# Hybrid encoder layer on eight cores: own buffers for the x tiles, a new order of loads, prompt work ahead of the keys

## The chip, the cores and the metric

One Trainium2 chip, one program on all eight of its cores, no communication between them. The time is in device microseconds of the slowest core. The kernel before took 395.83 us (median of three runs, 394.44 to 395.9). Its profiled execution took 394.65 us.

## The reference

One layer for two groups: 512 prompt tokens and 1024 sample tokens of 1024 channels, float32, with shared weights.

```python
mod = (silu(c) @ w_ada + b_ada)                      # 6 x 1024 per sequence: shift1, scale1, gate1, shift2, scale2, gate2
h = rmsnorm(x, g_attn) * (1 + scale1) + shift1
u, q, k, v = split(h @ w_in)                         # 512 columns each
q, k = rmsnorm per head of 64
f_out = Re(fft2(u over positions and the 128 channels of a group)) @ w_fmix
a_out = attention in a window of 8 rows x 16 columns of the token grid, with relative bias
x = x + gate1 * (concat(rmsnorm(f_out), rmsnorm(a_out)) @ w_o)
h2 = rmsnorm(x, g_ffn) * (1 + scale2) + shift2
x + gate2 * ((silu(h2 @ w_gate) * (h2 @ w_up)) @ w_down)
```

## The kernel before, in words

Each core owns 8 of the 64 grid columns: 192 tokens (OWN). For attention it needs a window of 24 columns, 576 tokens (KEYS). The DFT over positions runs over all tokens, so each core reads all twelve x tiles (128 tokens x 1024 channels, 512 KB each): eight of the sample group (t = 0 to 7), four of the prompt group (8 to 11). Every float32 product is made from parts: a high part (`hi`) and the rest (`lo`); ScalarE makes the high part of a tile, VectorE (in part GpSimd) the low part, and TensorE runs hi x hi, hi x lo, lo x hi.

The stages, in the order in which TensorE runs them before the change:

1. `dft_sample(t)` (line 1015) for t = 0 to 7: 24 matmuls each. It waits for the tile's table scaled by 1/rms (`ts_hi`, `ts_lo`) and for x's parts. From the second tile on it waits for all three first, then runs k outside and the three passes inside. `dft_prompt(t)` (line 1034) for the prompt tiles uses x unsplit.
2. `ada_unit(a)` (line 991), a = 0 to 23: the product silu(c) @ w_ada, in three groups of eight; each unit is one 1 MB load and four matmuls. Group 0 gives shift1 and scale1, group 1 gate1 and shift2, group 2 scale2 and gate2. `turn_mod(g)` (line 1006) turns a finished group, and VectorE's `mods(g)` adds b_ada.
3. `turn_window(k)` (line 1042), k = 0 to 7: turns the 576 window tokens of channel tile k, scaled by 1/rms, by a product with a diagonal matrix. ScalarE applies coef1 and shift1 (`m1`), VectorE splits the result into `h`. For k < 4 (EARLY) ScalarE copies the turned tile out first.
4. `keys(j)` (line 1082), j = 0 to 3, each with a weight unit of 512 KB. The two last windows are turned inside `keys(0)`. After `keys(0)` come the prompt tiles 10 and 11 and `maps` (the channel DFT times w_fmix). Then `key_sums(j - 1)` (line 1076), the squares of the keys summed per head, and two ada units (ADA_STEP). ScalarE's `root_k` (line 534) takes the root of the sums.
5. `values(j)` (line 1140), two ada units, `query_sums(j - 1)`, and the query tile `wide(UQ[j])`, four times.
6. `scores`, `fourier_u`, `attend` and so on (from line 1172), the output map, gate, up and down.

Order is written out by hand: an engine runs its instructions in program order, and waits are on semaphores. All loads but four are issued by SyncE in one queue (from line 363), each behind the wait for its buffer. What matters of these waits:

```python
def load_x(t):
    after(sp, x_used, x_free(t))
def load_ada(a):
    if a >= ADA_OWN + ADA_RING:
        sp.wait_ge(ada_used, a - 1)
    elif a >= ADA_GROUP:
        sp.wait_ge(*((x_used, 6) if a == ADA_GROUP else (window_turned, KT)))
```

There are ten buffers for twelve x tiles (X_BUF, line 64): tiles 6 and 7 go where tiles 3 and 4 were. So the load of tile 6 waits until the DFT of tile 3 is done, and everything that stands behind it in SyncE's queue waits too. Ada units 0 to 9 have a buffer of their own; units 10 to 23 share two (the ring), so the load of unit a waits until unit a - 2 is used. GpSimd issues the four loads of attention's masks and biases (2.2 MB) when sixteen ada units are used (line 447).

In the profile, line 1002 is an ada unit, 1010 `turn_mod`, 1029 `dft_sample`, 1038 `dft_prompt`, 1052 `turn_window`, 1079 `key_sums`, 1097 `keys`, 1121 `query_sums`, 1131 `maps`, 1155 `values`, 1105 and 1107 a `wide` product, 1182 `scores`. A float32 matmul that isn't split stands as two records, so one ada unit is "x8" and one prompt tile "x16".

## Time and profile before

| | us |
|---|---|
| median of three runs | 395.83 |
| profiled execution | 394.65 |
| its slowest core, span (core 0) | 392.9 |
| its fastest core, span (core 2) | 383.0 |
| TensorE busy (core 0) | 364.2 (93%) |
| VectorE busy (core 0) | 262.7 (67%) |
| ScalarE busy (core 0) | 212.8 (54%) |

The span runs from a core's first to its last instruction; the profiled execution is 1.75 us longer than the longest span. TensorE is at work in nearly all of the span, so what can be gained or lost is in its waits and in its clock. Its records give a start and a duration; in a stream of matmuls the starts, not the durations, tell the pace. The load engines moved 84.63 MB at a mean of 215 GB/s, and are busy almost without a break in the first 60 us.

### The profile page before, as it was taken

What the parts mean: (1) busy time and instruction counts of PE and PEld (TensorE: products, weight loads), DVE (VectorE), ACT (ScalarE), POOL (GpSimd) and SP (SyncE); (2) the same over time, 40 slices, a digit from 0 to 9 for tenths busy, and PEclk for the clock granted to TensorE, in tenths of its full rate; (3) what the DMA queues carried; (4) which work ended last, traced back from release to release, by engine and by line L of the source; (5) the groups of instructions that cost most, each with busy time, mean ns of one, the idle gap of its engine ahead of it and who ended that gap; (6) DMA issues with size and microseconds to landing.
All of it is one profiled execution on the core that took longest, in us unless ns stands there. A gap on an engine that the chain in (4) does not pass through costs nothing.

```text
span 392.9 us, 6156 instructions; the slowest of 8 cores (383.0 to 392.9 us)
## 1 busy us (share of the span) xinstructions
PE 364.2 (93%) x2404; PEld 323.2 (82%) x2404; DVE 262.7 (67%) x464; ACT 212.8 (54%) x406; POOL 67.2 (17%) x55
## 2 busy tenths in 40 slices
PE   0996999899996999999999969999999999999996
PEld 0993678777773777698889859999999999999996
DVE  2853309526874364385445998999999999799622
ACT  5752349533530232566787666876777776485400
POOL 0000000086020740004402000422222222000000
PEclk9999899999997999999999998999999999999999
DMA  7979995897789688413252732777666777639500
GB/s 215 315 242 283 357 326 208 247 309 273 269 255 314 251 321 280 148 55 108 106 217 77 264 142 93 231 238 224 235 218 234 234 223 226 226 101 352 168 12 20
DMA packets 21053, 84.63 MB, mean 215 GB/s; under 512 B 2448, under 2 KB 4128, under 8 KB 17824
## 3 DMA queue, kind: packets, MB, share of 16 engines
q1 hardware_dynamic: 20688, 81.98, 62.9%
q0 software_dynamic: 336, 2.26, 1.9%
q8 instruction: 19, 0.31, 0.3%
q14 instruction: 10, 0.08, 0.1%
HBM read 83.44 MB, written 0.79 MB: 214 GB/s over the span
## 4 chain that ended last, share of the span: by engine, by line
PE 72%; DMA 12%; DVE 9%; ACT 5%; issue 1%; SPq 1%; DVEq 0%
PE bank L1105 28%; PE bank L1107 11%; DMA x_raw<-in_x_tok 6%; PE bank L1097 5%; PE bank L1155 5%; PE bank L1002 4%; PE bank L1195 4%; DMA ada<-in_w_ada 3%; PE bank L1029 2%; DMA w_raw<-in_weights 2%; PE bank L1052 2%; DVE w_lo L714 2%; PE bank L1182 2%; PE bank L1104 2%; PE bank L1223 2%; ACT m L522 1%
## 5 line engine op out<-in xcount | busy, mean ns | idle before, releaser
L1105 PE MATMUL bank<-h,w_hi 128*128 128x388 f32 (+1 forms) x384 | 114.4, 369 | 0.1
L714 DVE TENSOR_TENSOR w_lo<-w_raw,w_hi 128x1024 fp32r<-128x1024 f32 x75 | 90.0, 1231 | 25.5 <-ACT w_hi L469 25.5
L469 ACT ACTIVATE w_hi<-w_raw 128x1024 fp32r<-128x1024 f32 x90 | 90.7, 1048 | 13.6 <-DMA w_raw<-in_weights 13.6
L1107 PE MATMUL bank<-h,w_lo 128*128 128x194 f32 (+1 forms) x336 | 86.2, 256 | 0.0
L1105 PEld LDWEIGHTS bank<-h,w_hi 128*128 128x128 f32 x384 | 71.2, 194 | 2.0 <-issue 1.7
L1107 PEld LDWEIGHTS bank<-h,w_lo 128*128 128x128 f32 x336 | 66.0, 196 | 0.0
L462 POOL TENSOR_TENSOR w_lo<-w_raw,w_hi 128x1024 fp32r<-128x1024 f32 x15 | 37.4, 2498 | 147.4 <-ACT w_hi L469 147.4
L1105 PE MATMUL bank<-act_hl,w_hi 128*128 128x384 f32 x176 | 50.0, 358 | 0.0
L1107 PE MATMUL bank<-act_hl,w_lo 128*128 128x192 f32 x168 | 42.1, 250 | 0.0
L1105 PEld LDWEIGHTS bank<-act_hl,w_hi 128*128 128x128 f32 x176 | 32.5, 188 | 0.0
L1107 PEld LDWEIGHTS bank<-act_hl,w_lo 128*128 128x128 f32 x168 | 32.1, 191 | 0.0
L1029 PE MATMUL bank<-ts_hi,x_hi 128*128 128x256 f32 x64 | 18.7, 314 | 14.0 <-DVE ts_hi L759 9.9
L1002 PE MATMUL bank<-ada,silu_pad 128*32 128x512 f32 x192 | 24.9, 623 | 6.7 <-DMA ada<-in_w_ada 3.3
L959 DVE SCALAR_TENSOR_TENSOR a<-gu,sg 128x128 f32<-128x128 f32 (+1 forms) x44 | 27.0, 654 | 0.2 <-ACT sg L689 0.2
L441 POOL TENSOR_SCALAR hf<-hf,coef 128x256 f32<-128x256 f32 (+1 forms) x16 | 13.4, 857 | 78.4 <-DVE hf L347 78.4
L1029 PEld LDWEIGHTS bank<-ts_hi,x_hi 128*128 128x128 f32 x64 | 13.0, 217 | 16.0 <-DVE ts_hi L759 9.9
L1155 PE MATMUL bank<-w_hi,h 128*128 128x512 f32 (+1 forms) x80 | 25.1, 394 | 0.0
L1097 PE MATMUL bank<-h,w_hi 128*128 128x288 f32 x128 | 22.8, 300 | 0.3 <-DVE h L800 0.2
L683 ACT ACTIVATE gu_tmp<-bank 128x388 f32<-128x388 f32 x22 | 10.8, 493 | 21.9 <-PE bank L1105 21.9
L1097 PEld LDWEIGHTS bank<-h,w_hi 128*128 128x128 f32 x128 | 18.7, 189 | 3.2 <-issue 2.9
L491 ACT ACTIVATE x_hi<-x_raw 128x1024 fp32r<-128x1024 f32 x11 | 11.6, 1051 | 16.0 <-DMA x_raw<-in_x_tok 16.0
L1105 PE MATMUL bank<-mix_hl,w_hi 128*128 128x384 f32 x64 | 19.7, 368 | 0.2
(161 smaller groups left out, 653.2 us busy)
## 6 DMA issues: line engine op xcount, KB each, us to landing
w_raw<-in_weights SPq DMA_DIRECT2D x90, 512.0 KB, 4.6
ada<-in_w_ada SPq DMA_DIRECT2D x24, 1024.0 KB, 11.4
x_raw<-in_x_tok SPq DMA_DIRECT2D x12, 512.0 KB, 12.2
nb_s<-in_bias_s POOLq DMA_DIRECT2D x1, 1536.0 KB, 14.9
ts_raw<-in_tab_s SPq DMA_DIRECT2D x1, 768.0 KB, 9.8
own<-in_xt_own SPq DMA_DIRECT2D x1, 768.0 KB, 11.7
y_t<-y SPq DMA_DIRECT2D x8, 96.0 KB, 3.0
nb_p<-in_bias_p POOLq DMA_DIRECT2D x1, 384.0 KB, 18.1
```

The lines of the kernel that those rows point to most:

```text
L441: pool.tensor_scalar(hf[:, k, :, c], hf[:, k, :, c], scalar_of(coef1, k, r), None, ALU.mult).then_inc(hf_scaled, 1)
L462: pool.tensor_tensor(w_lo[s][:], w_raw[s][:], w_hi[s][:].bitcast(F32), ALU.subtract).then_inc(w_ready["pool"], 1)
L469: act.activation(w_hi[s][:], w_raw[s][:], ACT.Copy).then_inc(w_hi_ready, 1)
L714: dve.tensor_tensor(w_lo[s][:], w_raw[s][:], w_hi[s][:].bitcast(F32), ALU.subtract).then_inc(w_ready["dve"], 1)
L959: dve.scalar_tensor_tensor(a32[:, j % 2, c], gu[:, j % 2, 1, c], gu[:, j % 2, 1, OWN + r:OWN + r + 1], sg[:, j % 2, c], ALU.add, ALU.mult) ...
L1002: last = pe.matmul(bank[PAD * q:PAD * q + PAD, ADA_BANK[g]], silu_pad[:, k], ada[a][:, 512 * q:512 * q + 512], start=k == 0, stop=k == KT - 1)
L1029: last = pe.matmul(bank[:, k // 2, 256 * (k % 2):256 * (k % 2) + 256], x[X_BUF[t]][:, 128 * k:128 * k + 128], table[:, t], start=t == 0 an ...
L1097: last = pe.matmul(bank[:, K_BANK[j] + c, 0:KC], a[:, k], h[:, k, i, KC * c:KC * c + KC], start=k == 0 and a is hi and i == 0, stop=k == K ...
L1105: last = pe.matmul(out[:, 0:2 * n], w[0], both, start=start, stop=stop)
L1107: last = pe.matmul(out[:, 0:n], w[1], hi, start=False, stop=False)
L1155: last = pe.matmul(out, h[:, 2 * i + k, a, c], b[:, k], start=i == 0 and k == 0 and e == 0, stop=i == FT - 1 and k == 1 and e == 2)
L1195: last = pe.matmul(bank[:, U_BANK, 0:2 * OWN], a[:, k], b[:, k].rearrange("p c n -> p (c n)"), start=k == 0 and e == 0, stop=k == KT - 1 a ...
```

## The change

- Every x tile has its own buffer; `x_order`, `x_load` and `x_free` are gone, and no x load waits.
- The small conditioning vector is loaded by itself and first; the rest of `vec` goes behind x tile 3. Silu waits for it alone.
- SyncE's order: ada units 0, 1, 2 between the x tiles 4 to 7, then unit 3, the prompt table, tiles 8 and 9, units 4 and 5, tiles 10 and 11, unit 6, weight 0, unit 7, weight 1 and so on.
- `dft_sample` runs its passes outside and k inside for every tile, and waits for each pass's operand at its start.
- One ada unit stands after each of the sample tiles 4 to 7 (before: two after tile 5, one after 6 and 7).
- All four prompt tiles, all eight windows and `maps` come ahead of the keys; EARLY is 6, and VectorE copies windows 6 and 7 out.
- `keys(0)` and `keys(1)` run interleaved over k. Their ada step is one instead of two, so each ada pair moves one step back; the last pair, 22 and 23, stands behind the last query tile.
- `key_sums(j - 1)` stands behind the ada pair, not ahead of it; `turn_mod(1)` moves into `values(1)`, `turn_mod(2)` to step 1 of attention.
- GpSimd waits for h ahead of its scaling of `hf`.

The core of the diff:

```diff
-X_BUF = (0, 1, 2, 3, 4, 5, 3, 4, 8, 9, 6, 7)
-ADA_AFTER = {5: (0, 1), 6: (2,), 7: (3,)}
+ADA_AFTER = {4: (0,), 5: (1,), 6: (2,), 7: (3,)}
-        ADA_STEP = {UK + j: (ADA_GROUP + 2 * j, ADA_GROUP + 2 * j + 1) for j in range(FT)}
-        ADA_STEP |= {UV[j]: (2 * ADA_GROUP + 2 * j, 2 * ADA_GROUP + 2 * j + 1) for j in range(FT)}
+        ADA_STEP = {UK + j: (ADA_GROUP + 2 * j - 2, ADA_GROUP + 2 * j - 1) for j in range(1, FT)}
+        ADA_STEP |= {UV[j]: (ADA_GROUP + 6 + 2 * j, ADA_GROUP + 7 + 2 * j) for j in range(FT)}
+        ADA_STEP[UQ[FT - 1]] = (ADA_UNITS - 2, ADA_UNITS - 1)
-        EARLY = 4
+        EARLY = 6
                 def load_x(t):
-                    after(sp, x_used, x_free(t))
-                    sp.dma_start(x_raw[X_BUF[t]][:], x_tok[t]).then_inc(x_in[X_BUF[t]], 16)
+                    sp.dma_start(x_raw[t][:], x_tok[t]).then_inc(x_in[t], 16)
...
+                sp.dma_start(vec[:, V_C:V_C + 16], vec_t[:, V_C:V_C + 16]).then_inc(c_in, 16)
                 load_x(0)
-                sp.dma_start(vec[:], vec_t).then_inc(vec_in, 16)
...
+                sp.dma_start(vec[:, V_GATTN:NV], vec_t[:, V_GATTN:NV]).then_inc(vec_in, 16)
+                load_x(4)
+                for t in range(5, TS):
+                    load_ada(t - 5)
+                    load_x(t)
+                load_ada(3)
                 sp.dma_start(tp[:], tab_p).then_inc(tp_in, 16)
...
+                load_x(TS)
+                load_x(TS + 1)
+                load_ada(4)
+                load_ada(5)
+                load_x(TS + 2)
+                load_x(TS + 3)
+                load_ada(6)
+                load_w(0)
+                load_ada(7)
+                load_w(1)
+                sp.dma_start(cs[:], dft_c).then_inc(const_in, 16)
+                sp.dma_start(wf[:], w_fmix.rearrange("g c d -> c g d")).then_inc(const_in, 16)
+                load_w(2)
+                load_ada(ADA_GROUP)
+                load_w(3)
                 sp.dma_start(own[:], xt_own).then_inc(own_in, 16)
+                load_ada(ADA_GROUP + 1)
+                load_w(4)
+                load_ada(ADA_GROUP + 2)
+                load_ada(ADA_GROUP + 3)
...
                 for n in range(UU):
                     load_w(RING + n)
-                    if n in ADA_STEP and n > UK:
+                    if n in ADA_STEP:
                         for a in ADA_STEP[n]:
-                            if a + 2 < ADA_UNITS:
+                            if ADA_GROUP + 4 <= a + 2 < ADA_UNITS:
                                 load_ada(a + 2)
...
+                    for i, (x, table, ready) in enumerate(passes):
+                        pe.wait_ge(ready, t + 1)
+                        if i == 0:
+                            pe.wait_ge(*((x_hi_ready, t) if t else (x_first_hi, 1)))
+                        for k in range(KT):
...
                 dft_prompt(0)
+                dft_prompt(1)
...
-                for k in range(EARLY + 2):
+                for k in range(KT):
+                    if k == 4:
+                        dft_prompt(2)
+                        dft_prompt(3)
                     for a in ADA_AT.get(k, ()):
                         ada_unit(a)
-                    turn_window(k)
                     if k == EARLY:
                         pe.wait_ge(gq_ready, 1)
                         turn_mod(0)
-                dft_prompt(1)
+                    turn_window(k)
+
+                pe.wait_ge(const_in, 32)
+                pe.wait_ge(t1_late_ready, 2 * (KT - EARLY))
...
+                for k in range(KT):
+                    pe.wait_ge(h_ready, k + 1)
+                    for j in range(2):
+                        keys(j, k)
+                for j in range(1, FT):
+                    if j > 1:
+                        for k in range(KT):
+                            keys(j, k)
                     for a in ADA_STEP[UK + j]:
                         ada_unit(a)
+                    key_sums(j - 1)
...
                     wide(UQ[j], bank[:, Q_BANK[j]], lambda k, i: h[:, k, i, OWN0:OWN0 + OWN])
+                    for a in ADA_STEP.get(UQ[j], ()):
+                        ada_unit(a)
```

## Rows read from the trace of the kernel before

**Rows 1.** The cores: span and mean granted TensorE clock.
```profile
core 0: 392.9 us, clock 0.982
core 2: 383.0 us, clock 0.994
```
**Rows 2.** TensorE in order of time, core 0: start, us, instructions, idle before.
```profile
54.40 2.10 PE L1002 MATMUL bank<-ada,silu_pad 128*32 128x512 f32 x16
79.50 1.92 PE L1002 MATMUL bank<-ada,silu_pad 128*32 128x512 f32 x16 [2.39 <-ACT hf L345]
107.73 1.92 PE L1002 MATMUL bank<-ada,silu_pad 128*32 128x512 f32 x16
118.51 1.06 PE L1002 MATMUL bank<-ada,silu_pad 128*32 128x512 f32 x8
122.88 1.94 PE L1002 MATMUL bank<-ada,silu_pad 128*32 128x512 f32 x8 [3.30 <-DMA ada<-in_w_ada]
163.75 1.45 PE L1182 MATMUL bank<-kt,qz 128*128 128x384 f32 x4
```
**Rows 3.** The same of core 2.
```profile
52.16 1.06 PE L1002 MATMUL bank<-ada,silu_pad 128*32 128x512 f32 x8 [0.35 <-DMA ada<-in_w_ada]
153.96 1.45 PE L1182 MATMUL bank<-kt,qz 128*128 128x384 f32 x4
```
**Rows 4.** TensorE's waits, core 0: us in total, times, longest us.
```profile
PE bank L1029 <- DVE x_lo L767: 4.1, 2, 3.9
```
**Rows 5.** Core 0 in stretches of 10 us; last columns: PEclk, load engines' share, GB/s.
```profile
0.00:10.00 10.00, 0.05 (x1) 0.06 (x1) 2.58 (x13) 5.34 (x9) 0.69 (x6) 1.00 0.76 213
10.00:20.00 10.00, 9.81 (x68) 9.64 (x69) 8.60 (x19) 7.74 (x15) 0.00 (x0) 1.00 0.98 322
20.00:30.00 10.00, 10.00 (x86) 9.38 (x88) 5.75 (x14) 5.16 (x9) 0.00 (x0) 1.00 0.81 238
40.00:50.00 10.00, 9.03 (x63) 6.83 (x62) 3.08 (x11) 3.75 (x8) 0.00 (x0) 0.83 1.01 358
120.00:130.00 10.00, 7.12 (x28) 5.33 (x29) 2.04 (x3) 0.33 (x1) 0.03 (x1) 0.66 0.99 319
```
**Rows 6.** SyncE's queue, core 0: start and us of the issues.
```profile
23.57 0.33 SPq L366 DMA_DIRECT2D x_raw<-in_x_tok  x1
148.80 1.19 SPq L374 DMA_DIRECT2D ada<-in_w_ada  x2
```
**Rows 7.** Core 2 in one stretch of 10 us, columns as in rows 5.
```profile
20.00:30.00 10.00, 10.00 (x88) 9.22 (x90) 5.16 (x12) 4.86 (x9) 0.00 (x0) 1.00 0.91 305
```
**Rows 8.** The chain that ended last, core 0: start, us, what.
```profile
52.10 2.38 PE bank L1052 x20
81.43 6.58 PE bank L1097 x48
88.01 0.97 PE bank L1079 x4
88.98 1.85 PE bank L1002 x16
138.10 0.52 PE bank L1121 x2
140.91 6.84 PE bank L1155 x30
```
**Rows 9.** ScalarE in order of time around `key_sums(2)`, core 0.
```profile
107.83 0.65 ACT L547 ACTIVATE sqk<-bank 128x576 f32<-128x576 f32 x1 [0.32 <-PE bank L1079]
108.38 0.73 ACT L538 ACTIVATE rk<-bank,eps_t 128x576 f32<-128x576 f32 x1
```
**Rows 10.** Loads of stretches 148.5:149.1, 149.1:150, 119.5:120.3, core 0: last, median us to landing.
```profile
ada<-in_w_ada SPq DMA_DIRECT2D x1, 1024.0 KB, 6.9
ada<-in_w_ada SPq DMA_DIRECT2D x2, 1024.0 KB, 7.8
ada<-in_w_ada SPq DMA_DIRECT2D x1, 1024.0 KB, 12.8
```

More of the change, by code:

```diff
@@ L502, in copy_mod, with copy_window @@
                     act.activation(mrow[:], bank[:, ADA_BANK[g]], ACT.Copy).then_inc(mrow_ready, 1)
[L504 to L510 removed]
+                def copy_window(k):
                     act.wait_ge(window_turned, k + 1)
@@ L583, in _ @@
                         root_q(j - 1)
-                    if j == FT - 1:
-                        copy_mod(2)
+                    if j == 0:
+                        copy_mod(1)
+                    if j == 1:
+                        hi_fourier()
                     act.wait_ge(w_used, UQ[j] + 1)
@@ L591, in _ @@
                 root_q(FT - 1)
+                copy_mod(2)
                 def root_mix(half):
@@ L1016, in dft_sample @@
                     passes = (x_hi, ts_hi, ts_hi_ready), (x_hi, ts_lo, ts_ready), (x_lo, ts_hi, x_ready)
-                    if t:
-                        for _, _, ready in passes:
-                            pe.wait_ge(ready, t + 1)
-                        steps = [(k, i) for k in range(KT) for i in range(3)]
-                    else:
-                        steps = [(k, i) for i in range(3) for k in range(KT)]
-                    for k, i in steps:
-                        x, table, ready = passes[i]
-                        if t == 0 and k == 0:
-                            pe.wait_ge(ready, 1)
-                            if i == 0:
-                                pe.wait_ge(x_first_hi, 1)
-                        last = pe.matmul(bank[:, k // 2, 256 * (k % 2):256 * (k % 2) + 256], x[X_BUF[t]][:, 128 * k:128 * k + 128],
-                                         table[:, t], start=t == 0 and i == 0 and k % 2 == 0, stop=t == TS - 1 and i == 2,
-                                         skip_group_check=True)
+                    for i, (x, table, ready) in enumerate(passes):
[3 more added lines that the diff above has]
+                        for k in range(KT):
+                            last = pe.matmul(bank[:, k // 2, 256 * (k % 2):256 * (k % 2) + 256], x[t][:, 128 * k:128 * k + 128],
+                                             table[:, t], start=t == 0 and i == 0 and k % 2 == 0, stop=t == TS - 1 and i == 2,
+                                             skip_group_check=True)
                     last.then_inc(x_used, 1)
@@ L1045, in turn_window @@
                     b = WINDOW_BANK[k % 2]
-                    if k >= EARLY + 2:
-                        pe.wait_ge(m1_ready, 2 * k - 2)
-                    else:
-                        after(pe, t1_ready, 2 * k - 2)
+                    after(pe, t1_ready, 2 * k - 2)
                     for i, (t, n) in enumerate(WINDOW_TILES):
                         out = bank[:, b, 128 * i:128 * i + n] if t < TS else bank[:, b + 1, 128 * (i - 3):128 * (i - 3) + n]
-                        last = pe.matmul(out, x_raw[X_BUF[t]][:, ch], diag[:, i, 0:n], start=True, stop=True)
+                        last = pe.matmul(out, x_raw[t][:, ch], diag[:, i, 0:n], start=True, stop=True)
                     last.then_inc(window_turned, 1)
@@ L1072, in _ @@
                         turn_mod(0)
-                dft_prompt(1)
+                    turn_window(k)
+                pe.wait_ge(const_in, 32)
+                pe.wait_ge(t1_late_ready, 2 * (KT - EARLY))
+                for half in range(2):
+                    last = pe.matmul(bank[:, MAPS_BANK + half], cs[:, 128 * half:128 * half + 128],
+                                     wf[:].rearrange("p g n -> p (g n)"), start=True, stop=True)
+                last.then_inc(maps_summed, 1)
                 def key_sums(j):
@@ L1121, in query_sums @@
                     pe.matmul(bank[:, Q_BANK[j], 0:OWN], ones_head[:], sqq[:], start=True, stop=True).then_inc(q_summed, 1)
-                for j in range(FT):
-                    keys(j)
-                    if j == 0:
-                        dft_prompt(2)
-                        dft_prompt(3)
-                        pe.wait_ge(const_in, 32)
-                        for half in range(2):
-                            last = pe.matmul(bank[:, MAPS_BANK + half], cs[:, 128 * half:128 * half + 128],
-                                             wf[:].rearrange("p g n -> p (g n)"), start=True, stop=True)
-                        last.then_inc(maps_summed, 1)
-                    if j:
-                        key_sums(j - 1)
+                for k in range(KT):
[6 more added lines that the diff above has]
+                            keys(j, k)
                     for a in ADA_STEP[UK + j]:
                         ada_unit(a)
+                    key_sums(j - 1)
                 def values(i):
@@ L1150, in values @@
                                 key_sums(FT - 1)
+                            if i == 1 and k == 1 and m == 0:
                                 turn_mod(1)
```

178 lines of the change are left out of this document (79 added, 99 removed).

## The prediction

> **What bounds the kernel now.** First read the cores: the spans differ by 10 us, and the time is that of the slowest [rows 1]. Then find where they part. The start of `scores` is a good mark, as all weights of q, k and v and all ada units lie ahead of it: core 0 reaches it at 163.75 [rows 2], core 2 at 153.96 [rows 3]. From the mark to the end core 0 needs 229.15 us and core 2 229.0 us. So the difference is made ahead of the mark, and the change too lies ahead of it. TensorE's waits come next, all of core 0: 4.1 us for x tiles [rows 4], 3.3 us for an ada unit and 2.4 us in front of the first ada pair of the keys [rows 2]. The stretches give the rest [rows 5]: in 20 to 30 us the load engines were busy only 0.81 of the time, since SyncE could not issue x tile 6 before 23.57 [rows 6]; in 40:50 and 120:130 the granted clock fell to 0.83 and 0.66. The level is 1.2 instead of 2.4 GHz while it is down; lost time is about the shortfall of the mean, 1.7 and 3.4 us. Each fall follows one of the long waits.
>
> I measure by three points: A, the landing of ada unit 7; M, the start of `scores`; and the end, M + 229.2. The profiled execution is span + 1.75 us.
>
> **Point A: loads.** Core 2 waited for unit 7 until 52.16 [rows 3]. Core 0 did not: its last two units run from 54.40 to 56.5, so unit 7 had landed by about 55.4 [rows 2]. The load engines stay saturated to that point but for the gap at 20:30. A saturated stretch moves 319 to 358 GB/s (322, 358, 319) [rows 5]; I take 0.32 MB/us, to which two of three are nearest. The new order puts three more loads of 512 KB (tiles 10 and 11, weight 0) ahead of unit 7: 1.57 MB / 0.32 = 4.9 us later. The gap goes, as no x load waits: (1 - 0.81) x 10 = 1.9 us earlier on core 0, 0.9 on core 2, whose share there was 0.91 [rows 7]. A is then 55.4 + 4.9 - 1.9 = 58.4 on core 0 and 52.16 + 4.9 - 0.9 = 56.2 on core 2.
> TensorE gains an early start from the separate conditioning load (below 2 us: silu and a table load no longer stand behind the whole `vec`), and the wait for tile 7 goes. Both are hidden: A is set by bytes. TensorE's own work up to unit 6 ends near 55 us, so it stands idle for 2 to 3 us before A. The three prompt tiles that came later (three of 1.9 us) are done in that shadow, which is the real gain of this part. If the loads were faster, TensorE's 55 us would be the next bound.
> The 40:50 stretch moved 358 GB/s, the two others 319 and 322 [rows 5]. The Trainium skill ("DMA: Bandwidth & Descriptors", section "Where 436 GB/s comes from") puts the limit of reads from HBM at about 358 GB/s per core; by that rule the trace agrees in one stretch of three, and what it would give is rival (b).
>
> **From A to M, TensorE's work in order** (durations: [rows 2, 8]). Unit 7 0.95; windows 4 to 7 4 x 1.19 = 4.75 (2.38 for two); `turn_mod` 0.9; VectorE's copy of window 7, which `maps` waits for, 0.7; `maps` 1.9; until h is ready 0.5; `keys(0)` and `keys(1)` 2 x 6.58 = 13.2 (VectorE makes one k of h in about 1.2 us and TensorE uses it for 1.65, so no wait); ada 8, 9 1.85; sums 0.97. `keys(2)` starts at A + 25.7: core 0 at 84.1, where it was 90.8 before (88.98 + 1.85 [rows 8]). So 6.7 us are won here, but 1.85 of it is an ada pair put off.
> `keys(2)` 6.58, ada pair 1.85, sums 0.97; the same for `keys(3)`: 18.8 together. Sum 44.5.
> Then a new wait. `values(0)` needs the root of `key_sums(2)`. Before, an ada pair of 1.85 us stood between them and covered it; now the pair stands ahead of the sums. The sums end, ScalarE squares (which waits for the same sums) for 0.55 and roots for 0.73: 107.83 + 1.28 = 109.1, 1.5 us past the end of the sums [rows 9]. Bounds 1.2 and 1.6; I take 1.5. Sum 46.0.
> `values(0)` 6.84 + sums 0.97; pair 1.85; query tile 2.3 (138.62 to 140.91 [rows 8]); `values(1)` 6.84 + `turn_mod` 0.9; units 16 and 17 1.9. Sum 67.6.
> Unit 17 is late now as before: it waited 3.3 us on core 0 because GpSimd's 2.2 MB of masks and biases, issued when sixteen units are used, share the engines. That trigger moves with the pairs. Between unit 15 and the need for unit 17 lay 9.9 us before (109.6 to 119.57 [rows 2]) and lie 11.0 now (query tile 2.3, `values(1)` 6.84, `turn_mod` 0.9, unit 16 0.95); landing took 13.2 us (109.6 to 122.8). So the wait shrinks to about 2; bounds 0 and 3.3. I take 1.8 for this one and its echo at the next pair. Sum 69.4.
> Two steps of sums, query tile, `values` and pair: 0.3 + 2.3 + 6.84 + 1.85 = 11.3 each, 11.5 with gaps. Sum 92.4.
> **The last pair** is what I watch most. Units 22 and 23 use the ring: their loads are issued when 20 and 21 are used, right behind one another. Before, `values` and a query tile lay between (9.6 us). Now only sums 0.3 and one query tile 2.3 do, while the load needs 6.9 us for the first and 8.7 for the second (2 x 7.8 - 6.9) [rows 10], issued as at 148.80 [rows 6]. TensorE waits some 3.4 us, runs unit 22, waits 1.3 us, runs unit 23: 9.4 us from the end of unit 21 to M, against 4.5 without a wait. Cost 4.7 us; bounds 3.5 and, with a landing of 12.8 [rows 10], 8. Nothing hides it: `scores(0)` is behind it in TensorE's queue. What it covers is small, the 0.3 us wait for the last squares. Sum 101.8, so M = A + 102.
> The moves of `turn_mod(1)`, `turn_mod(2)`, `copy_mod` and GpSimd's wait cost nothing, because a query tile or 4.2 us of `fourier_u` lies between each and its reader; without that cover each would cost 1 to 2 us. The order of passes in `dft_sample` can't matter where A is set by bytes.
>
> **Clock.** Three waits are like those that preceded a fall: before unit 7 (2 to 3 us), before unit 17 (about 2), before units 22 and 23 (3.4 + 1.3). A wait of 2.39 at 79.5 was followed by none, that of 3.30 by one of 3.4 us lost. I take one fall of 1.7 us per core in the mean, and two on the slowest of eight: bounds 0 and 6.8.
>
> **The sum.** Core 0: M = 58.4 + 102 = 160.4 without a fall, 162.1 with one, 163.8 with two, against 163.75. Core 2: 158.2 to 161.6, against 153.96: slower. So the spread between cores shrinks and the slowest hardly moves. I put the slowest M at 162.8, 1.0 us below the profiled execution: 393.7 on its scale (394.65). The median of the runs shown stands 1.2 us above that execution, so 394.8 beside 395.83. This is within 0.5% (2 us), about what a measurement of this kernel can tell from no change.
>
> **Rivals.**
> (a) Faster: no clock fall on the late cores. For it: core 2 had none (clock 0.994), and 2.39 us of waiting led to none. Against: 3.4 + 1.3 us at the last pair is more than any wait of this kernel between 60 us and the mark. The slowest M is then 160.4: 395.8 - 3.4 = 392.4.
> (b) Faster: loads keep the pace of 40:50, 358 GB/s, to A. The 14.4 MB that land between 10 us and A (16.6 MB in all, less 2.1 in the first 10 us, 213 GB/s [rows 5]) would take 40.3 us instead of 45.0, so A is 4.7 us earlier and TensorE's 55 us bound cuts that to some 3.5. Then 391.5. Against it: two saturated stretches of three at 319 and 322. The limit in the Trainium skill ("DMA: Bandwidth & Descriptors", section named above) is this same pace.
> (c) Slower, one mechanism: the last ada pair. If its loads need 12 us, as at 119.5, the wait is 8 instead of 4.7 and the clock falls for longer (3.4 us lost instead of 1.7): +3.3 + 1.7 on 394.8 gives 399.8; half of that, 397.9, already decides. It decides from a landing of unit 23 about 10.5 us after its issue. For it: eight cores now reach the place within 2 us of each other and load at once; against: landing of 8.7 us with nothing but a weight ahead.
> (d) The change doesn't bring A forward by the gap because SyncE's queue stalls elsewhere (units 8 to 11 still wait for windows): A + 1.9, 396.7, still no change.
>
> **Chances.** The forecast, with (d), 0.45, own range 393.0 to 397.5. (a) 0.22, (b) 0.10, (c) 0.18; 0.05 for something faster that I don't see. Faster by over 0.5% 0.35, within 0.5% 0.45, slower 0.20. The range that should hold 8 in 10: from between (b) and (a), 391.0, to short of the full price of (c), 398.8.
>
> **What would show it.** In the changed kernel's trace: load share near 1.0 in 20:30 and unit 7 landing at 56 to 59 us; `keys(2)` starting near 83 on all cores; 1.5 us idle ahead of the first `values` matmul, released by ScalarE's root; a wait for ada of 1 to 3 us near 122; waits of about 3.4 and 1.3 us for the last two units, near 150 to 157; and M at 159 to 163 on every core, the rest 229 us. Wrong would be: no wait at the last pair (then 3 to 5 us faster), a front that ends well before 56, or a stage behind M that changes by more than 1 us.

## The result, and the profile after

The changed kernel takes 413.42 us (median of four executions, 412.67 to 415.4), the kernel before 395.87 beside it (394.44 to 414.97; one of its four executions took 414.97, and its cores are not on record). The ratio is 1.048, 95% interval 1.037 to 1.059: slower, where 394.8 was forecast. The profiled execution took 412.67.

The cores come first, as in [rows 1]: span and mean granted TensorE clock of the changed kernel.
```profile
core 0: 409.2 us, clock 0.913
core 1: 410.5 us, clock 0.917
core 2: 407.8 us, clock 0.912
core 3: 410.9 us, clock 0.911
core 4: 410.1 us, clock 0.913
core 5: 410.4 us, clock 0.910
core 6: 392.9 us, clock 0.978
core 7: 402.7 us, clock 0.975
```
Six cores have a clock of 0.91, where before had 0.982 and 0.994 [rows 1]. They are whole pairs: 0/1, 2/3, 4/5. The row of tenths of the page (slowest core) says where it is lost, in slices of 10.3 us, counted from 0:
```profile
PE   0999998999899999599999997999999999999996
PEclk9999999888888888578888897999999999999999
```
Not in short dips, as the kernel before had, but in one stretch from slice 7 to 22. Here is its start on core 0 (stretch and length, then busy us of PE, PEld, DVE, ACT, POOL, then PEclk, load share, GB/s), and its end:
```profile
66.00:68.00 2.00, 1.75 (x12) 1.53 (x12) 1.93 (x5) 2.00 (x5) 0.00 (x0) 1.00 1.08 381
68.00:70.00 2.00, 2.00 (x17) 2.00 (x16) 1.97 (x4) 2.00 (x5) 0.00 (x0) 1.00 0.97 305
70.00:72.00 2.00, 2.00 (x17) 2.00 (x16) 1.93 (x4) 2.00 (x4) 0.00 (x0) 1.00 0.98 338
72.00:74.00 2.00, 2.00 (x17) 2.00 (x16) 1.93 (x5) 1.40 (x2) 0.00 (x0) 0.96 1.01 352
74.00:76.00 2.00, 2.00 (x16) 2.00 (x15) 2.00 (x3) 0.00 (x0) 0.00 (x0) 0.81 1.07 340
229.00:231.00 2.00, 2.00 (x15) 2.00 (x14) 1.14 (x3) 1.48 (x4) 1.72 (x1) 0.81 0.28 115
231.00:235.00 4.00, 4.00 (x27) 4.00 (x26) 3.90 (x10) 2.67 (x7) 0.00 (x0) 0.84 0.94 336
```
TensorE, VectorE, ScalarE and the load engines are all nearly full in the 5 us before the clock goes to 0.81, and TensorE has had no wait of much more than 1 us in the 15 us ahead of it. The level stays for some 160 us. That is neither of the two levels of which the prediction spoke (1.2 and 2.4 GHz). The Trainium skill ("TensorE: Matmul & The Clock Gate", section "Part 1: The HAM clock gate") tells of a third level of 13/16, 0.81, which a limiter of peak current sets for a whole die when a third core on it starts dense products. The level agrees. That it takes a whole die does not, in this trace: cores 6 and 7 went through the same stage at 1.00. In core 6's trace:
```profile
68.00:70.00 2.00, 2.00 (x17) 2.00 (x16) 1.94 (x4) 2.00 (x5) 0.00 (x0) 1.00 0.98 295
72.00:74.00 2.00, 2.00 (x17) 2.00 (x16) 1.97 (x3) 0.00 (x0) 0.00 (x0) 1.00 1.03 369
20.00:30.00 10.00, 10.00 (x86) 8.51 (x84) 6.19 (x14) 5.17 (x9) 0.00 (x0) 1.00 1.00 330
```
So core 6 shows what the schedule alone does. TensorE in order of time, core 6 (start, us, instructions, idle before):
```profile
55.22 1.06 PE L1005 MATMUL bank<-ada,silu_pad 128*32 128x512 f32 x8 [1.41 <-DMA ada<-in_w_ada]
79.85 1.24 PE L1082 MATMUL bank<-sqk,ones_head 128*128 128x288 f32 x4
101.91 0.70 PE L1152 MATMUL bank<-w_hi,h 128*128 128x512 f32 x2 [1.42 <-issue]
125.76 1.94 PE L1005 MATMUL bank<-ada,silu_pad 128*32 128x512 f32 x8 [2.64 <-DMA ada<-in_w_ada]
158.15 1.06 PE L1005 MATMUL bank<-ada,silu_pad 128*32 128x512 f32 x8 [2.57 <-DMA ada<-in_w_ada]
160.60 1.94 PE L1005 MATMUL bank<-ada,silu_pad 128*32 128x512 f32 x8 [1.39 <-DMA ada<-in_w_ada]
162.47 1.65 PE L1181 MATMUL bank<-kt,qz 128*128 128x384 f32 x2
```
They answer to [rows 2, 3]: unit 7, the sums ahead of `keys(2)`, `values(0)` behind its new wait, the units 16 and 17, the last pair, and M. On core 0 M is 170.90, 8.4 us later, and from M to the end it needs 238.3 us instead of 230.4: 8.4 + 7.9 = 16.3 us, the whole difference of the spans 409.2 and 392.9. Not all of it is the low level: core 0 began its keys, ahead of the fall, 1.5 us after core 6.
```profile
66.47 0.80 PE L1096 MATMUL bank<-h,w_hi 128*128 128x288 f32 x4 [0.25 <-DVE h L805]
65.00 0.80 PE L1096 MATMUL bank<-h,w_hi 128*128 128x288 f32 x4 [0.25 <-DVE h L805]
```
That leaves 14.8 us. In the five executions of this kernel that have cores of both kinds, the low ones are 12.0 to 15.6 us longer in the mean. That is the price of the low level.

Core 7, at full clock as well, has 402.7. It waits 12.8 us for ada units where core 6 waits 8.4; its worst places are the pair 16, 17 beside the masks and the last pair:
```profile
131.10 1.54 PE L1005 MATMUL bank<-ada,silu_pad 128*32 128x512 f32 x8 [4.38 <-DMA ada<-in_w_ada]
167.84 1.94 PE L1005 MATMUL bank<-ada,silu_pad 128*32 128x512 f32 x8 [4.84 <-DMA ada<-in_w_ada]
172.17 1.65 PE L1181 MATMUL bank<-kt,qz 128*128 128x384 f32 x2
```
Two things are to be explained, then: the long low level, and a schedule that isn't faster even without it.

### The profile page after: what moved, and what is told of

Same layout as the page of the kernel before. It is cut to its first block, busy times and chain, and to the rows that moved or that the text cites. A ratio compares the mean times of both kernels' runs of the same rounds, so it can differ in the third digit from the quotient of the medians.

```text
span 410.9 us, 6165 instructions; the slowest of 8 cores (392.9 to 410.9 us)
## 1 busy us (share of the span) xinstructions
PE 384.3 (94%) x2404; PEld 337.9 (82%) x2404; DVE 262.1 (64%) x468; ACT 214.4 (52%) x410; POOL 71.8 (17%) x55
## 4 chain that ended last, share of the span: by engine, by line
PE 74%; DMA 12%; SPq 7%; DVE 5%; issue 1%; ACT 0%; DVEq 0%; ACTq 0%
PE bank L1105 28%; DMA ada<-in_w_ada 12%; PE bank L1107 11%; PE bank L1096 7%; PE bank L1152 6%; PE bank L1194 5%; PE bank L1005 4%; SPq L350 4%; PE bank L1181 3%; SPq L358 2%; PE bank L1222 2%; DVE w_lo L712 2%; PE bank L1104 2%; PE bank L1082 1%; PE bank L1045 1%
## 5 line engine op out<-in xcount | busy, mean ns | idle before, releaser
L712 DVE TENSOR_TENSOR w_lo<-w_raw,w_hi 128x1024 fp32r<-128x1024 f32 x75 | 101.6, 1386 | 29.4 <-ACT w_hi L460 29.4
L1105 PEld LDWEIGHTS bank<-h,w_hi 128*128 128x128 f32 x384 | 71.6, 195 | 1.0 <-issue 1.0
L453 POOL TENSOR_TENSOR w_lo<-w_raw,w_hi 128x1024 fp32r<-128x1024 f32 x15 | 39.6, 2641 | 151.6 <-ACT w_hi L460 151.6
L1005 PE MATMUL bank<-ada,silu_pad 128*32 128x512 f32 x192 | 28.8, 700 | 6.4 <-DMA ada<-in_w_ada 6.2
L1152 PE MATMUL bank<-w_hi,h 128*128 128x512 f32 (+1 forms) x80 | 28.3, 439 | 1.4 <-issue 1.4
L1096 PE MATMUL bank<-h,w_hi 128*128 128x288 f32 x128 | 24.5, 318 | 0.2 <-DVE h L805 0.2
L1096 PEld LDWEIGHTS bank<-h,w_hi 128*128 128x128 f32 x128 | 20.7, 211 | 1.4 <-DVE h L805 1.1
L1152 PEld LDWEIGHTS bank<-w_hi,h 128*128 128x128 f32 (+1 forms) x80 | 16.2, 206 | 5.7 <-issue 1.9
L1025 PE MATMUL bank<-ts_hi,x_hi 128*128 128x256 f32 x64 | 10.2, 306 | 10.4 <-DVE ts_hi L754 10.4
L1005 PEld LDWEIGHTS bank<-ada,silu_pad 128*32 128x32 f32 x192 | 4.6, 116 | 18.4 <-DMA ada<-in_w_ada 11.5
L1025 PEld LDWEIGHTS bank<-ts_hi,x_hi 128*128 128x128 f32 x64 | 8.9, 207 | 12.9 <-DVE ts_hi L754 12.1
## 6 DMA issues: line engine op xcount, KB each, us to landing
nb_p<-in_bias_p POOLq DMA_DIRECT2D x1, 384.0 KB, 18.0
```

Of the source, the lines that this page charges most:

```text
L453: pool.tensor_tensor(w_lo[s][:], w_raw[s][:], w_hi[s][:].bitcast(F32), ALU.subtract).then_inc(w_ready["pool"], 1)
L712: dve.tensor_tensor(w_lo[s][:], w_raw[s][:], w_hi[s][:].bitcast(F32), ALU.subtract).then_inc(w_ready["dve"], 1)
L1005: last = pe.matmul(bank[PAD * q:PAD * q + PAD, ADA_BANK[g]], silu_pad[:, k], ada[a][:, 512 * q:512 * q + 512], start=k == 0, stop=k == KT - 1)
L1025: last = pe.matmul(bank[:, k // 2, 256 * (k % 2):256 * (k % 2) + 256], x[t][:, 128 * k:128 * k + 128], table[:, t], start=t == 0 and i == ...
L1096: last = pe.matmul(bank[:, K_BANK[j] + c, 0:KC], a[:, k], h[:, k, i, KC * c:KC * c + KC], start=k == 0 and a is hi and i == 0, stop=k == K ...
L1105: last = pe.matmul(out[:, 0:2 * n], w[0], both, start=start, stop=stop)
```

## The experiments

Whether a pair is low is seen in every execution, as its mean clock is recorded: below I call a pair low if it is at 0.94 or less. The changed kernel has 19 of 24 pairs low (six executions with the profiled ones). As this differs from one execution to the next, experiments are read by that count and by the spans of the pairs that are not low, and not by the median alone. The experiments ran on five chips. On four of them the kernel before had 5 of 268 pairs low, on the fifth 5 of 28. Ratios are of like with like; where only some executions of a kernel had a low pair, they are of those without one, called undisturbed.

**1. Where does the low level come from?** Four edits of the changed kernel, on one chip (before there: 396.1 us, 0 of 28 low).

Key tiles 0 and 1 one after the other, so that the first is paced by h:
```diff
-                for k in range(KT):
-                    pe.wait_ge(h_ready, k + 1)
-                    for j in range(2):
+                for j in range(2):
+                    for k in range(KT):
+                        if j == 0:
+                            pe.wait_ge(h_ready, k + 1)
                         keys(j, k)
```


> The changed kernel, with keys(0) and keys(1) one after the other again instead of interleaved over k. The changed kernel's trace shows six of eight cores at a granted clock of 0.81 from 73 us to about 225 us, and the fall comes 6 us into the interleaved keys. Theory D (the dense keys stage draws the clock down): the clock stays at 1.00 past 73 us on most cores and the time is near 395 us. Theory L (everything at once: saturated loads while all engines are busy in 60 to 73 us) and theory F (the front without pauses): the clock still falls to 0.81 and the time is 411 to 416 us.


419.94 us (406.33 to 423.01), 7 of 16 low. The fall at 73 us is gone, and another has come at 142. Core 0 of this kernel:
```profile
70.00:72.00 2.00, 1.86 (x12) 1.63 (x12) 1.93 (x4) 2.00 (x3) 0.00 (x0) 1.00 1.03 369
74.00:76.00 2.00, 2.00 (x17) 2.00 (x16) 2.00 (x3) 1.38 (x3) 0.00 (x0) 1.00 1.02 330
142.00:144.00 2.00, 2.00 (x10) 1.58 (x8) 0.56 (x1) 2.00 (x2) 2.00 (x3) 0.81 0.97 330
```
SyncE holds weight 2 and everything behind it until h is complete (`sp.wait_ge(h_ready, KT)` ahead of `load_w(2)`):


> The changed kernel, but SyncE issues weight 2 and all that is behind it only when h is complete (near 74 us), so that the loads pause from about 60 us on. Theory L: with the load engines idle in 60 to 74 us the clock does not fall, and the time is 395 to 402 us (the held loads cost a few us of waits for ada units 8 to 11). Theory D and theory F: the clock falls as before near 73 us, time 414 to 420 us.


423.55 us (411.75 to 432.78), 7 of 20 low, none in the profiled execution; no core that stayed up has a span below 400.6 us, as the loads are then late. This run alone would have fitted the theory that saturated loads are the cause.

The gap of before in the loads put back (`sp.wait_ge(x_used, t - 2)` ahead of x tiles 6 and 7):


> The changed kernel, but x tiles 6 and 7 are loaded only when tiles 4 and 5 of the DFT are used, as in the kernel before (own buffers kept). This brings the pause of the loads near 20 us back and sets the whole of what follows back by about 2 us. Theory F (a front in which loads and TensorE never pause): the clock stays up on more cores, time near 397 us. Theories L and D: the clock falls to 0.81 at some 75 us, 412 to 417 us.


416.24 us, ratio 1.050 (1.042 to 1.057), 13 of 24 low. In its trace one pair falls, at 75 us, in the same stage. A gap at 20:30 doesn't prevent it.

The ada units where they stood before (called the ring kernel below; copies and turns of `mod` 1 back too):
```diff
-        ADA_STEP = {UK + j: (ADA_GROUP + 2 * j - 2, ADA_GROUP + 2 * j - 1) for j in range(1, FT)}
-        ADA_STEP |= {UV[j]: (ADA_GROUP + 6 + 2 * j, ADA_GROUP + 7 + 2 * j) for j in range(FT)}
-        ADA_STEP[UQ[FT - 1]] = (ADA_UNITS - 2, ADA_UNITS - 1)
+        ADA_STEP = {UK + 1: (8, 9, 10, 11), UK + 2: (12, 13), UK + 3: (14, 15)}
+        ADA_STEP |= {UV[j]: (2 * ADA_GROUP + 2 * j, 2 * ADA_GROUP + 2 * j + 1) for j in range(FT)}
```


> The changed kernel with four ada units behind the first two key tiles, so that each later pair stands where it stood in the kernel before and the last pair again has values(3) between load and use; key_sums stand ahead of the pairs again; turn_mod(1) is back in values(0). My prediction's step on the last pair says 4.7 us of waiting there and 1.4 us ahead of values(0); so the mark M comes 5 to 7 us earlier on a core of full clock. If the fall to 0.81 is fixed by what happens before 73 us, it comes all the same and the time is 405 to 410 us; nothing ahead of 78 us is changed.


403.44 us, ratio 1.018 (1.013 to 1.023), 15 of 16 low. So the new places of the ada units and of the sums cost 10 us (413.4 to 403.4), and do not bring the low level, which comes here without them. The one pair that stayed up has spans of 384.0 and 385.2 us, below any of before's slowest cores.

**2. Are the saturated loads the cause?** Two edits on a chip where before has 5 of 28 low (408.09 us; 394.18 to 396.61 in the executions without one).

All loads of ada units 8 to 23 left out (one buffer is read again and again, so these products are not the reference's), and `own` loaded late:


> The changed kernel with most of its loads beyond 60 us left out: ada units 8 to 23 all read one buffer that is loaded once (so gate1, shift2, scale2 and gate2 are not the reference's), and the block of own tokens is loaded after the last query weight. TensorE, VectorE and ScalarE do the same work, and TensorE loses its waits for ada units. Theory L (the clock falls to 0.81 where saturated loads meet all engines at work): no fall in any core, spans of 380 to 386 us, time 382 to 388. Theory D (dense key matmuls alone draw it down): the fall at 73 us stays on most cores, time 395 to 405.


409.88 us (404.52 to 433.69), 10 of 16 low. Core 2 of this kernel falls in the same stage, at about 69 us, with load engines that are 0.65 busy and then idle (second column from the right), which ends the theory that saturated loads are needed:
```profile
66.00:68.00 2.00, 2.00 (x17) 2.00 (x16) 1.95 (x4) 2.00 (x5) 0.00 (x0) 1.00 0.65 197
68.00:70.00 2.00, 2.00 (x17) 2.00 (x16) 1.93 (x4) 2.00 (x5) 0.00 (x0) 0.94 0.00 0
```
The kernel before with 5.5 MB of more loads (GpSimd loads `own` seven times over from 59 us):


> The kernel before, with more loads while its keys begin: from the end of the eighth DFT tile and coef1 on (about 59 us) GpSimd loads the 768 KB of own tokens seven times over, in halves, two under way at a time, 5.5 MB in all, where before the load engines were busy 0.48 of 60 to 70 us. Results are unchanged. Theory L: granted clock falls to 0.81 on part or most of the cores between 65 and 85 us, time 410 to 416. Theory D and theory F (the front without pauses): no fall, time 396 to 402, as a few loads land later.


425.59 us (419.91 to 435.93), 4 of 16 low, none in the profiled execution, so no early fall there. It is slow for a reason of its own: GpSimd waits 47.3 us in all for its seven loads, scales the Fourier halves `hf` only behind them, and VectorE and ScalarE wait for that (26.9 and 33.1 us), which ends in one wait of TensorE, ahead of 130.12:
```profile
PE bank L1087 <- ACT sqk L554: 13.7, 1, 13.7
```

The ring kernel with keys apart, and the same with `own` loaded behind the weights:


> The changed kernel with both edits tried so far: four ada units behind the first two key tiles (which took 10 us off the changed kernel's time, 413.4 to 403.4, at the low clock) and keys(0) and keys(1) one after the other (which moved the fall from 73 us to about 142 us in the profile, and left 9 of 16 core pairs without one). Without a fall the spans would be 385 to 389 us, time 388 to 391. Theory D says no fall at 73 us; theory L says the fall can come as well where loads are saturated and the engines restart after a wait, and this kernel has fewer such waits: I expect it on 0 to 40% of the core pairs, so 389 in the best runs, 403 to 410 in the others.

> As the kernel of the run before (ring, keys apart), and the 768 KB of own tokens loaded after the last query weight instead of between 66 and 70 us. Theory L: fewer falls than in the run before, time 387 to 391 where there is none. Theories D and F: the same share of falls as in the run before.


408.14 and 405.64 us; 7 and 8 of 16 low, in the traces from 126 and from 142 us on, none near 73. Pairs that stayed up: 383 to 392 us.

**3. Gapless products alone, or only beside the other engines?** All are edits of the ring kernel; the first two ran on a chip where before has 3 of 100 low, the third on the chip of experiment 1. First: TensorE waits for all of h, then runs keys 0 and 1 without a gap.
```diff
-                for k in range(KT):
-                    pe.wait_ge(h_ready, k + 1)
+                pe.wait_ge(h_ready, KT)
+                for k in range(KT):
                     for j in range(2):
```


> The ring kernel (15 of 16 core pairs fell to 0.81 at 72 to 73 us), with TensorE held until all eight k of h are ready, so that the two interleaved key tiles run 13 us without a gap, but while ScalarE has finished the maps of h and VectorE soon has. About 8 us of the shadow of h are given up: +6 to +8 us. Theory D (dense TensorE work alone brings the fall): most pairs fall again, some 8 us after the keys start, near 85; time 409 to 412. Rival E (it takes dense TensorE work beside full ScalarE and VectorE): most pairs keep 1.00 up to 110 us; the pairs that do end at 391 to 396, and 393 to 413 for the slowest core.


400.36 us, ratio of undisturbed executions 1.009 (1.006 to 1.012), 3 of 36 low. The early fall is gone in the trace, though the keys are as dense as ever.

Three idle products in the stretch in which TensorE has little to do ahead of the keys:
```diff
                 pe.wait_ge(const_in, 32)
+                for i in range(3):
+                    pe.matmul(bank[:, 6], cs[:, 0:128], wf[:].rearrange("p g n -> p (g n)"), start=True, stop=True)
                 pe.wait_ge(t1_late_ready, 2 * (KT - EARLY))
```


> The ring kernel with three idle products of 0.95 us each, into a free bank, in the stretch of 2 to 3 us in which TensorE waits for the copies of the last windows before the maps; some of them overshoot (up to +2 us). Theory R (the restart after the idle stretch at 62 to 66 us brings the fall): fewer than half of the pairs fall, 388 to 404 us. Theory D (the dense keys bring it): 14 or more of 16 pairs fall at 72 to 75 us as before, 403 to 406 us.


405.04 us, ratio 1.022 (1.019 to 1.026), 20 of 20 low. It isn't the restart after an idle stretch: without that stretch every pair falls. It also falls sooner. On core 4 the first keys run at 67.27, and the mean of the next 2 us is already 0.82:
```profile
68.00:70.00 2.00, 2.00 (x16) 2.00 (x15) 1.93 (x4) 2.00 (x5) 0.00 (x0) 0.82 0.96 332
```
On core 0 of the changed kernel 7 us lie between the two (66.47 and 73.5). So what TensorE does in the few us ahead of the keys counts as well; how much of it is needed was not measured.

One idle product behind each k of h, and the keys gapless behind all of them (shown against the first of these edits): TensorE neither rests nor runs dense keys beside the two others.
```diff
-                pe.wait_ge(h_ready, KT)
+                for k in range(KT):
+                    pe.wait_ge(h_ready, k + 1)
+                    pe.matmul(bank[:, 6], cs[:, 0:128], wf[:].rearrange("p g n -> p (g n)"), start=True, stop=True)
```


> As the run with TensorE held until all of h is ready, but TensorE isn't idle meanwhile: behind each k of h it makes one idle product of 0.95 us into the bank that keys(0) overwrites later, so it is about 0.8 busy at full clock beside ScalarE and VectorE, and runs the two interleaved key tiles without a gap behind that, beside GpSimd alone. Theory E (the fall takes gapless TensorE work beside full ScalarE and VectorE): at most 4 of 20 pairs low, none near 72 to 85 us; 393 to 399 us, some 3 us less than that run, as the keys start at full clock. Rival I (in that run the idle stretch at half clock protected, and gapless keys from full clock bring the fall anyway): over half of the pairs fall, between 76 and 86 us; 408 to 412.


399.09 us, ratio 1.007 (1.005 to 1.010), 0 of 20 low. Core 0 of this kernel:
```profile
72.00:74.00 2.00, 1.92 (x5) 0.30 (x3) 1.95 (x4) 2.00 (x3) 0.00 (x0) 1.00 0.98 295
78.00:80.00 2.00, 2.00 (x17) 2.00 (x17) 1.15 (x2) 0.00 (x0) 0.67 (x1) 1.00 0.21 86
82.00:84.00 2.00, 2.00 (x17) 2.00 (x16) 0.00 (x0) 0.00 (x0) 2.00 (x4) 1.00 0.00 0
```
In the first line the three engines are busy, but TensorE with five long products and few weights to load; in the others it has the dense keys (x17), with GpSimd alone beside them. Neither brings a fall; both at once did. Which of VectorE and ScalarE matters, and whether the weight loads do, was not taken apart. The loads are quiet in the last line, but they were in the thin-load kernel too, which fell.

**4. The later fall, and a version that would beat both.** The ring kernel with keys apart waits for ada units at 104 to 133 us, beside GpSimd's 2.2 MB of masks and biases. Moving that trigger (`pool.wait_ge(ada_used, 2 * ADA_GROUP)`) moves the waits: to 20 units used, the same in the kernel before, and to all 24.


> The ring kernel with keys apart (7 of 16 pairs fell, at 140 to 145 us after waits of 2 us for ada units at 115 to 130), with GpSimd's 2.2 MB of masks and biases issued when 20 ada units are used instead of 16, about 12 us later. The waits for ada units 17 to 19 go (2 to 4 us less), and the short falls to half clock behind them. If the late fall comes from these waits and restarts: 0 to 2 pairs in 16 fall and the slowest core ends at 384 to 390, so 386 to 392. If it comes from the total of work, the falls stay with some 7 of 16 pairs: 404 to 408.

> The kernel before with that one edit: masks and biases issued when 20 ada units are used. Its wait of 3.3 us for an ada unit near 119 us goes, and with it the fall of the clock that cost some 3.4 us on core 0: 388 to 393 us, ratio 0.985 to 0.995. Rival: the masks collide with the ring loads of the last four units instead, the wait moves to 140 to 150 us: 395 to 397. If dense work without pauses brings falls, here too a pair may fall to 0.81: then 404 or more in some executions.

> The ring kernel with keys apart and the masks and biases issued when all 24 ada units are used (20 in the run before, where 6 of 48 pairs fell, core 0 at 141 us behind a wait of 3.4 us). The waits for units 20 to 23 shrink from 3.4 to 5.5 us per core to below 2 us; GpSimd's subtractions then end near 170 instead of 158, and the first heads of the scores may wait up to 3 us. If the late fall comes from the long waits: at most 1 pair in 20 falls, and the time is 389 to 394. If it doesn't: 2 or more of 20 fall. If the scores wait for GpSimd: 394 to 397 without falls.


20 units: 394.91 us over twelve executions, 6 of 48 low. Undisturbed the ratio is 0.994 (0.992 to 0.997); but in five of the twelve a pair was low and the time 403.8 to 409.8, where before had a low pair in 2 of 25. In the kernel before: 397.88 us, 1.0025 (0.9996 to 1.0055), 2 of 44, no gain; the wait only moves. All 24 units: 406.03 us, 1.024 (1.021 to 1.027), 0 of 24 low. The waits for ada units behind 80 us are gone on cores 0 and 3 and at most 1.8 us long on the others, but the scores wait until VectorE, behind GpSimd's masks, has their sums; on core 0:
```profile
174.14 1.01 PE L1182 MATMUL bank<-kt,qb 128*128 128x192 f32 x2 [14.26 <-DVE p_stat L886]
```
I had expected at most 3 us there. Then the other way, masks as early as their memory allows, without and with `own` late:


> The ring kernel with keys apart, the masks and biases issued as soon as GpSimd has scaled the Fourier halves (10 ada units used), near 92 us instead of 115, where the load engines are 0.65 busy. Own, the weights and 2.2 MB then share the engines at 92 to 105. Waits for ada units 17 to 23 fall from 3.4 to 5.5 us per core to below 2. If the late fall comes from these waits: at most 2 pairs in 24 low, 386 to 391 us. If the waits only move to units 12 to 15 near 100 us: 391 to 396 and falls in 3 or more pairs of 24.

> The same with own loaded behind the weights of q, k and v, which takes 1 MB out of the stretch ahead of 92 us. Fewer waits near 100 us than the run above: 385 to 391 us and at most 2 pairs in 24 low; if the total of work and not the waits brings the late fall, 8 of 24 low as in its parent, and 402 to 407.


410.37 us, 12 of 32 low; and 408.88 us, 18 of 56 low (undisturbed 1.000, 0.996 to 1.005). Both miss the 386 to 391 and 385 to 391 that I had hoped for: in the first the waits move to 105 to 113 us and grow, to 5.1 us on core 0 and 6.3 on core 4.

The first of these two also shows the low level in a third place, the x transforms. Core 2 of it:
```profile
16.00:20.00 4.00, 4.00 (x35) 4.00 (x34) 3.90 (x9) 3.94 (x8) 0.00 (x0) 1.00 0.90 308
20.00:22.00 2.00, 2.00 (x18) 2.00 (x17) 1.90 (x5) 0.58 (x1) 0.00 (x0) 0.85 1.13 371
113.00:117.00 4.00, 1.76 (x16) 0.20 (x8) 0.00 (x0) 0.00 (x0) 4.00 (x6) 0.68 0.79 252
178.00:180.00 2.00, 2.00 (x12) 2.00 (x12) 2.00 (x5) 1.98 (x4) 0.00 (x0) 0.83 0.00 0
```
Four us with TensorE, VectorE and ScalarE all full stand ahead of it, as at 66 to 72. The level again holds for some 160 us, through a stretch in which TensorE had little to do. But the same row stands in the changed kernel, on seven of its eight cores, with no fall behind it. Its core 0:
```profile
16.00:20.00 4.00, 4.00 (x35) 4.00 (x35) 3.86 (x10) 3.94 (x8) 0.00 (x0) 1.00 0.98 321
20.00:24.00 4.00, 4.00 (x36) 4.00 (x35) 2.82 (x7) 2.68 (x5) 0.00 (x0) 1.00 0.96 315
```
So three full engines are what stood ahead of each early fall, and not a sign that one must follow.

**5. Back to the changed kernel itself.** The paced filler there, and the filler with masks at 20 units:


> The changed kernel itself with the paced filler: key tiles 0 and 1 without a gap only once all of h is ready, an idle product behind each k of h. Costs some 8 us of TensorE's time against core 6 of the changed kernel (392.9 us at full clock), so spans of 397 to 402. Theory E: none of the pairs falls at 72 us and at most 2 in 20 at all; 400 to 404 us, 9 to 13 less than the changed kernel although TensorE makes more products. Rival (the ring edits and not the pacing kept the clock): over half of the pairs fall, 418 to 422.

> The ring kernel with the paced filler (0 of 20 pairs low, 399.1 us, 3.6 us of waits for ada units on core 0) and the masks issued at 20 ada units. The waits move behind unit 19 and shrink as they did with keys apart: 394 to 398 us, at most 1 pair in 20 low.


The first: 422.52 us, 8 of 24 low, against the "at most 2 in 20" of my theory and the "over half" of its rival. In its trace the pairs 0/1 and 2/3 were low before the edit is reached, from 20 us on; core 0:
```profile
16.00:20.00 4.00, 4.00 (x36) 4.00 (x35) 3.86 (x10) 3.94 (x8) 0.00 (x0) 0.99 0.97 326
20.00:22.00 2.00, 2.00 (x18) 2.00 (x17) 1.93 (x4) 0.82 (x2) 0.00 (x0) 0.81 1.04 367
```
The two pairs that were up at 72 us passed the keys at 1.00. That fits the theory, but two pairs can't carry it, and the chip was another. So the cause is shown in the ring kernel alone; in the changed kernel itself the expectation failed, and the fewer low pairs (8 of 24 after 19 of 24) can be the chip's. The second: 400.42 us, 1.011 (1.005 to 1.016), 2 of 20 low, expected 394 to 398 and 1. No version beats the kernel before: what is quicker without the low level has it more often.

## Why the prediction was wrong

**The step that failed is "Clock".** It priced short falls to half clock behind waits, at 1.7 us each, "bounds 0 to 6.8". What happened is a fall to 0.81 out of full activity, for some 160 us, worth 14.8 us between cores 0 and 6 and 12.0 to 15.6 us in five executions. Gapless key tiles beside full VectorE and ScalarE bring it: shown in the ring kernel, where the stage as it stands gave 15 of 16 low pairs, and filled 20 of 20, while a gapless stage with the two others mostly idle gave 3 of 36, and a paced one 0 of 20. Saturated loads are not needed (experiment 2). The prediction named the interleaved keys only as "no wait, 13.2 us": it took a full engine as pure gain. Before, core 0 had one such stretch at 68:72, with VectorE at 2.96 of 4 us and ended by a wait; that profile never showed the level. The page of the Trainium skill cited above does state one of 0.81 for three or more cores of a die at dense products, and I had not weighed it: as a rival it would have had the right sign, with a price to be worked out from the busy TensorE of the stage.

**A second step was too small: the waits for ada units, and the half clock behind them.** Point by point against core 6, which kept its clock:

| step | forecast | core 6 |
|---|---|---|
| load share 20:30 | near 1.0 | 1.00 |
| A, unit 7 | 56.2 to 58.4 | 55.22 (all cores: 55.2 to 57.5) |
| A to `keys(2)` | 25.7 | 25.5 (80.71 by the start of its first product) |
| new wait ahead of `values(0)` | 1.5 | 1.42 |
| wait for the pair 16, 17 | 1.8 | 2.64 |
| last pair | 3.4 + 1.3 | 2.57 + 1.39 |
| M | A + 102 | A + 107.3 |
| M to end | 229.2 | 230.4 |

Up to `values(0)` the sum held within 1 us. Behind it come some 4.5 us more than forecast, about all of it from half clock after the waits (the two misses of the waits, +0.8 and -0.7, cancel), where I had one fall of 1.7 in the mean. Core 6 in these stretches, (1 - 0.76) x 10 and (1 - 0.90) x 10, and of (1 - 0.69) x 10 the part ahead of M:
```profile
120.00:130.00 10.00, 7.36 (x35) 3.97 (x33) 0.88 (x1) 0.42 (x1) 0.00 (x0) 0.76 1.01 313
130.00:140.00 10.00, 10.00 (x50) 7.80 (x52) 8.02 (x10) 3.37 (x5) 8.28 (x7) 0.90 0.69 229
160.00:170.00 10.00, 9.40 (x38) 6.52 (x38) 2.50 (x8) 2.90 (x5) 0.00 (x0) 0.69 0.11 43
```
Core 7 has unit 7 at 57.52 and M at 172.17, 114.7 us instead of 102. Of the 12.7 us too much, some 6.7 are half clock (means of 0.83, 0.93, 0.90 and 0.78 in the four stretches of 10 us from 130 on, and 0.70 in 170:180), 2.6 the wait for the pair 16, 17 (4.38 instead of 1.8), and only 0.7 the last pair (4.84 + 0.53 instead of 3.4 + 1.3). Two waits of 1.4 and 1.7 us, for the ada pair of `keys(3)` and for squares of the queries, were not in the sum at all. Its last two loads took 9.2 us to land, against 6.9 on core 6. So rival (c) did not come as it was priced: the last pair waited 4.0 and 5.4 us and not 8, and the longer half clock of which it spoke came behind other waits too.

In the five executions in which a pair of the changed kernel stayed up, the later of its two cores ended at 396.8 to 402.7. Against the forecast slowest span of 392.0 (M at 162.8 and 229.2 us) that is 5 to 11 us too much. The 10 us between the changed kernel and the ring kernel are the waits that the ring edit takes away, measured where nearly all pairs are low: the pair 16, 17 and the last pair, priced at 1.8 + 4.7, and the wait ahead of `values(0)`, priced at 1.5, with the half clock behind them. Going by the pairs that stayed up, "394.8, no change" would have been too low without the low level too.

**What held.** The front: the gap closed, A bound by bytes, the prompt tiles in the shadow of unit 7. Rivals (a), (b) and (d) did not come. The median adds up as 387 + 16 + 10 = 413: some 387 us for the ring kernel without the low level (385.2 + 1.8, from one pair only; a slowest of eight is rather later), 16 for the level, which is what then remains to the ring kernel's 403.4, and 10 for the waits. The second term is a remainder and not a measurement of its own; where the slowest of eight ends without the level is not known.

**Still open.** The later fall, at 126 to 152 us in the traces: it was absent where the waits were short (0 of 24), but GpSimd's subtractions moved along with them, beside an idle TensorE, and the paced filler had 0 of 20 with waits of up to 3.8 us. What decides whether a pair falls in a stage in which three engines are full is not known: at the keys of the ring kernel 15 of 16 did, at 16 to 20 us of the changed kernel none of four, in its trace. Why pairs and not single cores fall, and whether eight cores in step make it likelier than eight that are 10 us apart as before, was not tried.

## To carry to other kernels

Before an interleaving or a merged stage is priced as a gain, look for stretches in which TensorE, VectorE and ScalarE are all nearly full for several us, as in 68:72 here; add a case in which the chip grants 0.81 for the next 160 us, here 12 to 16 us of 400, and give it a chance and not a certainty. Put units that reuse a ring at least one landing time (7 to 9 us for a pair here, up to 13 beside other loads) behind the unit whose buffer they take. And compare the cores that kept their clock with those that didn't, in one trace: the one kind shows the schedule, the difference the price of the clock, once what they differed by ahead of the fall is taken off.

## What the runs showed of the hardware

- A third level of the clock, 0.81. At the x transforms and the keys it was entered from full activity, and in every trace kept it was left after 158 to 164 us, with TensorE full or nearly idle meanwhile: at 20 to 180 us, 73 to 234 us, and 142 to 301 us in three kernels (the last is the ring kernel with keys apart, core 0 below).
```profile
140.00:142.00 2.00, 2.00 (x13) 1.19 (x13) 0.70 (x2) 1.27 (x3) 0.00 (x0) 0.98 0.01 2
142.00:144.00 2.00, 2.00 (x17) 0.41 (x16) 1.92 (x2) 0.99 (x2) 0.00 (x0) 0.81 0.45 119
299.00:301.00 2.00, 2.00 (x15) 2.00 (x14) 0.27 (x1) 0.80 (x3) 1.65 (x1) 0.81 0.57 219
301.00:303.00 2.00, 2.00 (x17) 2.00 (x15) 1.97 (x6) 2.00 (x4) 0.00 (x0) 1.00 0.83 223
```
- It takes core pairs (0/1, 2/3, 4/5, 6/7), and both cores of a pair or none, in every execution recorded here. Six executions of 432 to 447 us, one of them of the kernel before, have all four cores of one die at a mean of 0.81 to 0.85 over the whole span, so a longer low level on a whole die exists too; no trace of one was kept. Of the changed kernel's pairs 19 of 24 had it, of a kernel with one more full stretch 20 of 20, of the kernel before 10 of 296 beside the experiments.
- Inside the low level the clock still falls to half behind a wait (a mean of 0.68 in 113:117 of core 2 in experiment 4, below 0.81).
- Moving 2.2 MB of loads earlier (from 105 to 111 us to 92) or later (to 127 to 130, or 151 to 158) chose which work waits for them, and never took the waiting away.
